# Gate and sample projections of a hybrid decoder step: from TensorE passes to elementwise sums on VectorE and GpSimd

## The chip, the cores and the metric

The kernel runs on all 8 cores of one Trainium2 chip, one program with different data on each. The metric is the device time in microseconds of the slowest core. Each core has a matrix engine (TensorE), three others that work elementwise (VectorE, ScalarE, GpSimd), and SyncE, whose queue here only starts transfers.

## The reference, cut to what matters

One layer, for a prompt of 1024 tokens and for 8 single sample tokens, each with a condition vector c:

```python
mod = silu(c) @ w_ada + b_ada                  # 1024 -> 3 x 1024
shift, scale, gate = split(mod, 3)
z = (x * (1 + scale) + shift) @ w_in           # all projections in one: cq, ckv, kr, g_mla, gq, gk, gv, glr, g_gla
mla = latent_attention(z) * silu(g_mla)        # 8 heads, latent keys, a paged cache for the samples
gla = rms_norm(gated_linear_attention(z)) * silu(g_gla)
y = layer_norm(alpha * x + gate * (concat(mla, gla) @ w_out))
```

The change concerns two matrix-vector products: `gate`, for the prompt's c and for the sample's, and the sample token's projections with w_in. All data is float32.

## The kernel before

Each core owns 128 of the 1024 prompt tokens and one sample token. It computes keys and latents of all 8 blocks of tokens itself, so that no core waits for another. Weights lie in SBUF as 8 slices of 128 input rows: slice k has the rows 128k to 128k+127 on the partitions and up to 1024 output columns.

The program is written out by hand: each engine has one list of instructions, in a fixed order, and semaphores join them. An instruction that waits holds up everything behind it on its engine, also on SyncE, whose list starts the loads. TensorE's list goes like this:

1. Modulation rows, and the projection of all blocks by the columns of w_a (`z_half`), up to 73 us.
2. The stage of the gates. For each block i, `gate(i)` on TensorE gives the decay's logits, VectorE's `gate_parts(i)` splits them, ScalarE takes a softplus, GpSimd's `log_decay(i)` makes la(i), TensorE's `suffix(i)` sums it over tokens, ScalarE's `suffix_decay(i)` exponentiates, and GpSimd's `decayed_keys(i)` scales the keys. Between them stand `own(0)` and `own(1)`, the own tokens' projections with w_c0 and w_c1.
3. `own(2)` with w_c2, then the key products with the tokens (the loop at L894 to L912), in exact high and low halves that ScalarE (`block_hi`, `keys_hi`) and VectorE (`block_lo`, `keys_lo`) make. Queued behind the first four pairs on VectorE is the sample's state, which signals `state_ready`; TensorE's sum of `s_sq` ahead of the key products waits for it. Attention's helpers and the sample's small products are dealt out over the loop (`between`).
4. `own(3)` with w_c3, `keys(p)` with `keys_out(p)` on ScalarE and VectorE (one half each, and both must have read a pair of banks before it is written again), the state S, and the scores of 8 heads.
5. The transposes of cache and weights (`cache_turned`, `weights_turned`), `weighted`, the output projection and the norm. PSUM banks go round in three pairs (`UNITS`); `take(name)` waits until the pair's earlier user was read.

The sample's projection is a pass over a weight matrix by `rows_of`: the sample's column of slice k is the stationary operand, 32 columns wide, slice k (512 columns) moves, and the four 32-row groups of the bank each collect two slices. ScalarE copies the bank out (`sample_part`, into `zsb`), and TensorE's `by_columns` adds the four rows and turns the result into columns:

```python
for k in range(KT):
    g = k % 4
    mm(banks[32 * g:32 * g + 32, bank, :], st[:, k, :], w[:, k, :], start=(k < 4), stop=(k >= 4))
```

There are four such passes, over w_c0 (between gate(0) and gate(1)), w_c1 (between suffix(2) and own(1)), w_c2 (in the key products) and w_c3 (ahead of own(3)), and a fifth over w_gate, 1024 columns wide, with both condition vectors and a bias, ahead of `sample_scores(0)`; two matmuls with `pick0` then spread the prompt's gate row over all partitions. w_c2 and w_c3 use the same buffer (RH), which later takes half of the keys; w_c0 lies where the key halves are written later; w_gate lies where w_out is loaded.

## Time and profile before

| | us |
|---|---|
| three runs | 295.39, 295.61, 273.46 |
| median | 295.39 |
| the profiled execution | 273.77 |
| its span on the slowest core (core 0) | 271.6 |
| spans of the 8 cores in it | 268.2 to 271.6 |
| TensorE busy, of the span | 241.8 |

The profile is of one execution. Its span runs from the first to the last instruction; 2.2 us of the time lie around it. A timeline row gives start, duration, engine, line, operation, output and inputs with their sizes (partitions x elements), the count, and in brackets the idle time before it and who ended it. A float32 matmul shows as two records, so a pass of 8 matmuls is x16. `128*32` is the stationary operand. Rows of one kind that follow each other are merged; successive TensorE pieces overlap by some hundredths of a microsecond. `s_RB`, `s_RH` and the like are buffers that several tensors share; `banks` is PSUM.

### The profile page before, as it was taken

To read this page: it belongs to the slowest core of one execution; us is meant where nothing else is said; L and a number is where in the kernel's file an instruction comes from. 1 tells how busy PE (TensorE), PEld (TensorE's weight loads), DVE (VectorE), ACT (ScalarE), POOL (GpSimd) and SP (SyncE) were. 2 spreads that over 40 slices of the span, in tenths; PEclk is the share of its full clock that TensorE was granted. 3 is DMA by queue.
4 is the path that set the end of the run, shared out by engine and by line. 5 is a ranking of instruction groups with operands and counts; after the bars stand their busy time and mean duration, and the time that the engine had idled before them with its cause. 6 is when DMAs were issued, how large, how long until landed. Compare 5 with 4: busy or idle time off the path is not lost.

```text
span 271.6 us, 4793 instructions; the slowest of 8 cores (268.2 to 271.6 us)
## 1 busy us (share of the span) xinstructions
PE 241.8 (89%) x1921; PEld 163.1 (60%) x1921; DVE 105.4 (39%) x243; ACT 97.4 (36%) x234; POOL 50.6 (19%) x105
## 2 busy tenths in 40 slices
PE   0349999998989989899999989999999999999980
PEld 0019689567824445557878974474554899973530
DVE  0024171226633311191066436237491534331156
ACT  1242260317147554654062031328692333200010
POOL 2000000006916168903072410002000000000000
PEclk9999999999979999999799999999999999999997
DMA  6999999789998930000007199619300994000002
GB/s 162 286 341 323 340 345 314 257 276 310 283 360 242 373 116 0 2 0 1 2 0 306 40 384 317 115 43 205 106 0 2 292 302 183 0 2 2 0 0 79
DMA packets 9431, 45.60 MB, mean 168 GB/s; under 512 B 1761, under 2 KB 2753, under 8 KB 7106
## 3 DMA queue, kind: packets, MB, share of 16 engines
q1 hardware_dynamic: 8594, 42.58, 49.9%
q0 software_dynamic: 448, 2.62, 2.6%
q8 instruction: 15, 0.25, 0.4%
q10 hardware_dynamic: 368, 0.10, 0.2%
q14 instruction: 6, 0.05, 0.1%
HBM read 43.37 MB, written 0.87 MB: 163 GB/s over the span
## 4 chain that ended last, share of the span: by engine, by line
PE 85%; DMA 6%; DVE 3%; ACT 3%; issue 1%; SPq 1%; DVEq 0%; ACTq 0%
PE banks L476 71%; PE banks L907 8%; PE banks L479 6%; DMA s_RW<-w_a 6%; SPq L377 1%; ACT s_RG L1217 1%; DVE s_RA L1930 1%; DVE s_RA_parts L1559 0%; ACT s_RA_parts L1217 0%; DVE s_ZA L1572 0%; ACT s_krT L1217 0%; DVE s_attT L1738 0%; DVE s_small L1921 0%; ACT s_junk L1217 0%; DVE s_RA L1919 0%
## 5 line engine op out<-in xcount | busy, mean ns | idle before, releaser
L476 PE MATMUL banks<-s_RA_parts,s_RH_parts 128*128 128x432 f32 x192 | 42.4, 378 | 4.6 <-DVE s_RA_parts L1559 3.7
L476 PEld LDWEIGHTS banks<-s_RA_parts,s_RH_parts 128*128 128x128 f32 x192 | 37.5, 199 | 9.2 <-issue 6.5
L1545 DVE TENSOR_TENSOR s_RH_parts<-s_RX,s_RH_parts 128x512 fp32r<-128x512 f32 x16 | 10.5, 688 | 34.0 <-ACT s_RH_parts L1217 34.0
L907 PE MATMUL banks<-s_RB_parts,s_RA_parts 128*128 128x256 f32 x112 | 23.6, 309 | 0.0
L907 PEld LDWEIGHTS banks<-s_RB_parts,s_RA_parts 128*128 128x128 f32 x112 | 18.3, 200 | 1.4 <-issue 1.0
L1217 ACT ACTIVATE s_RA<-banks 128x128 f32<-128x128 f32 (+4 forms) x17 | 7.5, 445 | 26.8 <-PE banks L476 26.8
L1217 ACT ACTIVATE s_RG<-banks 128x512 f32<-128x512 f32 (+2 forms) x20 | 8.8, 458 | 22.8 <-PE banks L476 15.5
L907 PE MATMUL banks<-s_RB_parts,s_RX_parts 128*128 128x256 f32 x56 | 16.3, 291 | 0.0
L476 PE MATMUL banks<-s_RH,s_ZA 128*128 128x128 f32 x128 | 15.8, 277 | 0.3 <-ACT s_RA L1217 0.3
L476 PE MATMUL banks<-s_RA,s_cs 128*32 128x512 f32 x32 | 5.8, 830 | 11.5 <-ACT s_cs L1217 9.3
L476 PEld LDWEIGHTS banks<-s_RH,s_ZA 128*128 128x128 f32 x128 | 14.9, 192 | 0.6 <-issue 0.6
L476 PE MATMUL banks<-s_RB,s_hO 128*128 128x512 f32 x32 | 15.2, 599 | 0.0
L476 PE MATMUL banks<-s_RB,s_qt_mix 128*128 128x512 f32 x32 | 14.7, 602 | 0.0
L476 PE MATMUL banks<-s_RH,s_hO 128*128 128x512 f32 x32 | 14.3, 595 | 0.0
L1217 ACT ACTIVATE s_RH_parts<-s_RX 128x512 fp32r<-128x512 f32 x16 | 9.3, 621 | 9.6 <-DMA s_RX<-x_T 7.5
L1087 POOL TENSOR_TENSOR s_rtmp<-s_ZA,s_rope 128x16 f32<-128x16 f32 x8 | 2.3, 285 | 49.8 <-DVE s_ZA L1572 49.2
L1217 ACT ACTIVATE s_RH<-banks 128x512 f32<-128x512 f32 (+1 forms) x10 | 6.8, 682 | 12.4 <-PE banks L479 9.8
L907 PEld LDWEIGHTS banks<-s_RB_parts,s_RX_parts 128*128 128x128 f32 x56 | 11.2, 200 | 0.0
L1217 ACT ACTIVATE s_ZA<-banks 128x512 f32<-128x512 f32 (+1 forms) x4 | 2.3, 581 | 22.5 <-PE banks L476 22.5
L476 PE MATMUL banks<-s_RB,s_st 128*32 128x512 f32 x64 | 9.1, 705 | 1.1 <-DVE s_ZA L1572 0.8
L476 PEld LDWEIGHTS banks<-s_RH,s_hO 128*128 128x128 f32 x32 | 6.0, 190 | 6.6 <-issue 6.2
L1738 DVE COPY_PREDICATED s_attT<-s_mask,banks 128x512 f32<-128x512 uint8 x8 | 5.9, 736 | 10.2 <-PE banks L476 10.2
(266 smaller groups left out, 416.8 us busy)
## 6 DMA issues: line engine op xcount, KB each, us to landing
s_RA<-w_scale SPq DMA_DIRECT2D x4, 1024.0 KB, 14.7
s_RX<-x_T SPq DMA_DIRECT2D x8, 512.0 KB, 24.9
s_RB<-w_shift SPq DMA_DIRECT2D x4, 1024.0 KB, 27.9
s_RB<-w_c SPq DMA_DIRECT2D x2, 2048.0 KB, 14.1
s_RX<-x_tok SPq DMA_DIRECT2D x8, 512.0 KB, 18.8
s_RH<-w_c SPq DMA_DIRECT2D x2, 2048.0 KB, 14.5
s_RB<-w_gatec SPq DMA_DIRECT2D x2, 2048.0 KB, 13.1
s_RB<-w_out SPq DMA_DIRECT2D x2, 2048.0 KB, 14.5
```

The source lines that it names most:

```text
L377: sp.dma_start(dst, src).then_inc(S(name), 16)
L476: return nc.tensor.matmul(out, lhsT, rhs, start=start, stop=stop)
L479: return nc.tensor.transpose(out, v, ident[0:n, 0:n])
L907: last = nc.tensor.matmul(out, v, w, start=(first and n == 0), stop=(i == T - 1 and k % 2 == 1 and n == 2), skip_group_check=True)
L1087: g.tensor_tensor(rtmp[:, 0, 0:hf], kr[:, hf:ROPE], rope[:, i, 1, 0:hf], ALU.mult)
L1217: return nc.scalar.activation(out, in_, func, **more)
L1545: v.tensor_tensor(hT_lo[:, u % 4], x_half(i, half), hT_hi[:, u % 4], ALU.subtract).then_inc(S("U_lo"), 1)
L1738: v.copy_predicated(attT[:], mask[:, lv, :].unsqueeze(1).unsqueeze(1).to_broadcast([P, 2, 2, P]), banks[:, 0:2, 0:256].rearrange("p b (h i ...
L1930: step(v.scalar_tensor_tensor(out=res[:, c], in0=res[:, c], scalar=bag[:, 0:1], in1=g_ln[:, c], op0=ALU.subtract, op1=ALU.mult))
```

## The change

The sum over the 8 slices is taken elementwise: each slice is multiplied by its 128 values of the condition or of the sample's h, one per partition, and added up; only then does TensorE sum over the 128 partitions, with a matrix of ones. The engines share the work:

- VectorE: the samples' sums over w_c0 and w_c1 (8 terms each, 512 wide; a term is one fused operation), in pieces among gate_parts(1) to the first key subtraction, and the sample's gate (8 terms, 1024 wide): four ahead of `keys_out(0)`, the others among the bank copies.
- GpSimd: the sums over w_c2 and w_c3 (a product and an addition per term, 512 wide), the first behind the last decayed keys, the second ahead of the gathers of the cache, and the prompt's gate (1024 wide) behind the gathers, with the product of sgg in its middle.
- TensorE: the five passes go. Two matmuls of 512 columns and 32 small ones for the gate stay, now behind `weights_turned(2)`.
- ScalarE: the four copies of `sample_part` and one half of the gate row's copy go.
- SyncE: the load of w_c3 waits for GpSimd's first sum, the second broadcast of krT for its second, w_out for both gate sums (its first half also for `gp_done`). The gate's bias is loaded as 128 equal rows and added at the end.

```diff
--- before.py
+++ after.py
-        rows_g, rows_y = cut(RA, 0, D), cut(RA, D, D)
+        gate_sum, rows_y = cut(RA, 0, D), cut(RA, D, D)
+        gate_term, s_gate_sum = cut(RA, 2560, D), w_gate[:, 0, :]
...
-        zsb = cut(RW, 0, 512)
+        s_sum = [cut(RW, 0, 512), sb("s_sum", [P, 512])[:]] * 2
+        s_term = {2: cut(RG, 2736, 512), 3: cut(RG, 3248, 512)}
...
             sp.wait_ge(S("own_done"), 3)
-            sp.wait_ge(S("pass_done"), 4)
+            sp.wait_ge(S("s_summed_pool"), 1)
             load(w_c[3], a["w_c3"], "w_c_in3")
             sp.wait_ge(S("KX_done"), T - 1)
...
             sp.wait_ge(S("own_done"), 4)
+            sp.wait_ge(S("s_summed_pool"), 2)
             load(KT_rope[1], krT[NOPE:QK, :].unsqueeze(1).to_broadcast([ROPE, 4, SEQ]), "kr_in1")
...
-            sp.wait_ge(S("gate_rows"), 1)
+            sp.wait_ge(S("KT_done"), 4)
+            load(gateP[:], a["b_ada_gate"].to_broadcast([P, D]), "b_gate_in")
+            sp.wait_ge(S("gate_summed"), KT)
+            sp.wait_ge(S("s_gate_summed"), KT)
             for half in (1, 0):
+                if half == 0:
+                    sp.wait_ge(S("gp_done"), 1)
                 load(w_out[:, 4 * half:4 * half + 4, :], a["w_out"][:, 4 * half:4 * half + 4, :], f"w_out_in{half}")
...
             pe.wait_ge(S("w_c_in0"), 16)
-            pe.wait_ge(S("zA_ready"), 7)
-            rows_of(2, st, w_c[0], 512).then_inc(S("pass_done"), 1)
             gate(1)
             T1(4)
...
             pe.wait_ge(S("w_c_in1"), 16)
-            pe.wait_ge(S("zsb_ready"), 1)
-            rows_of(2, st, w_c[1], 512).then_inc(S("pass_done"), 1)
             own(1, 1, range(0, 2))
             T1(7)
...
-            by_columns(small_columns(0), zsb, 4, fold_s).then_inc(S("s_folded"), 1)
+            pe.wait_ge(S("s_summed"), 1)
+            by_columns(small_columns(0), s_sum[0], 4, ones[:, 0:1]).then_inc(S("s_folded"), 1)
...
-            pe.wait_ge(S("zsb_ready"), 2)
+            pe.wait_ge(S("s_summed"), 2)
...
-                       (3, 0): [sample_turned], (3, 1): [lambda: pass_c(2, 2), lambda: queries_turned(0)],
+                       (3, 0): [sample_turned], (3, 1): [lambda: queries_turned(0)],
...
-            pass_c(3, 3)
             pe.wait_ge(S("kdb_ready"), 1)
-            by_columns(small_columns(64), zsb, 4, fold_s).then_inc(S("s_folded"), 1)
+            pe.wait_ge(S("s_summed_pool"), 1)
+            by_columns(small_columns(64), s_sum[2], 4, ones[:, 0:1]).then_inc(S("s_folded"), 1)
             pe.wait_ge(S("att_copied"), T)
...
-            pe.wait_ge(S("zsb_ready"), 4)
+            pe.wait_ge(S("s_summed_pool"), 2)
             pe.wait_ge(by_dve, at("s_gz"))
-            by_columns(small_columns(68), zsb, 4, fold_s).then_inc(S("s_folded"), 1)
+            by_columns(small_columns(68), s_sum[3], 4, ones[:, 0:1]).then_inc(S("s_folded"), 1)
...
-            take("gr")
-            for half in range(2):
-                pe.wait_ge(S(f"w_gate_in{half}"), 16)
-            pe.wait_ge(S("b_gate_in"), 16)
-            rows_of(pair("gr")[0], cs, w_gate, D, bias=krT).then_inc(S("gate_rows"), 1)
+            weights_turned(0)
             sample_scores(0)
-            take("gp")
-            read("gr")
-            for q in range(2):
-                mm(banks[:, pair("gp")[q], :], pick0, rows_g[:, 512 * q:512 * q + 512])
-            by_columns(small_columns(104), rows_g, KT, fold_s).then_inc(S("gp_done"), 1)
-            weights_turned(0)
             cache_turned(1, "a")
             weights_turned(1)
             cache_turned(1, "b")
             weighted(0)
             weights_turned(2)
+            take("gp")
+            pe.wait_ge(S("gate_summed"), KT)
+            for q in range(2):
+                mm(banks[:, pair("gp")[q], :], ones[:], gate_sum[:, 512 * q:512 * q + 512])
+            pe.wait_ge(S("s_gate_summed"), KT)
+            by_columns(small_columns(104), s_gate_sum, KT, ones[:, 0:1]).then_inc(S("gp_done"), 1)
             cache_turned(1, "c")
...
+            def sample_terms(c):
+                pool.wait_ge(S(f"w_c_in{c}"), 16)
+                for k in range(KT):
+                    w, scale = w_c[c][:, k, :], st[:, k, 1:2]
+                    if k == 0:
+                        step(g.tensor_scalar(s_sum[c], w, scale, None, ALU.mult))
+                        continue
+                    settle()
+                    step(g.tensor_scalar(s_term[c], w, scale, None, ALU.mult))
+                    settle()
+                    last = g.tensor_tensor(s_sum[c], s_sum[c], s_term[c], ALU.add)
+                    if k < KT - 1:
+                        step(last)
+                    else:
+                        last.then_inc(S("s_summed_pool"), 1)
+            pool.wait_ge(S("s_folded"), 2)
+            pool.wait_ge(S("gate_done"), T)
+            pool.wait_ge(S("zn_ready"), T)
+            sample_terms(2)
...
+            pool.wait_ge(by_pe, at("s_v_done"))
+            pool.wait_ge(S("cum_done"), 2)
+            sample_terms(3)
...
+            def gate_terms(ks):
+                for k in ks:
+                    pool.wait_ge(S(f"w_gate_in{k // 4}"), 16)
+                    if k == 0:
+                        pool.wait_ge(by_pe, at("s_q_done"))
+                        pool.wait_ge(S("q_done"), 2)
+                        pool.wait_ge(S("QT_done"), 2)
+                        g.tensor_scalar(gate_sum, w_gate[:, 0, :], cs[:, 0, 0:1], None, ALU.mult).then_inc(S("gate_summed"), 1)
+                        continue
+                    pool.wait_ge(S("gate_summed"), k)
+                    step(g.tensor_scalar(gate_term, w_gate[:, k, :], cs[:, k, 0:1], None, ALU.mult))
+                    settle()
+                    g.tensor_tensor(gate_sum, gate_sum, gate_term, ALU.add).then_inc(S("gate_summed"), 1)
+            gate_terms(range(4))
             pool.wait_ge(S("sgg_silu"), 1)
             pool.wait_ge(S("late_in"), 16 * 4)
             g.tensor_tensor(sgg[:], sgg[:], g_gla, ALU.mult).then_inc(S("sgg_gained"), 1)
 
-            pool.wait_ge(S("QT_done"), 2)
+            gate_terms(range(4, KT))
+            pool.wait_ge(S("gate_summed"), KT)
             g.memset(o_sb, 0.0).then_inc(S("o_zero"), 1)
...
+            def sample_terms(c, ks):
+                for k in ks:
+                    w = w_c[c][:, k, :]
+                    if k == 0:
+                        dve.wait_ge(S(f"w_c_in{c}"), 16)
+                        dve.wait_ge(S("pass_done"), 1)
+                        ins = v.tensor_scalar(s_sum[c], w, st[:, 0, 1:2], None, ALU.mult)
+                    else:
+                        settle()
+                        ins = v.scalar_tensor_tensor(out=s_sum[c], in0=w, scalar=st[:, k, 1:2], in1=s_sum[c], op0=ALU.mult, op1=ALU.add)
+                    if k < KT - 1:
+                        step(ins)
+                    else:
+                        ins.then_inc(S("s_summed"), 1)
             gate_parts(0)
             gate_parts(1)
             latent(5)
+            sample_terms(0, (0, 1))
             gate_parts(2)
+            sample_terms(0, (2,))
             gate_parts(3)
             latent(6)
+            sample_terms(0, (3, 4))
             gate_parts(4)
             latent(7)
+            sample_terms(0, (5, 6, 7))
...
+            sample_terms(1, (0, 1))
             gate_parts(6)
+            sample_terms(1, (2, 3))
...
+            sample_terms(1, (4, 5))
             gate_parts(7)
+            sample_terms(1, (6, 7))
...
+            def sample_gate_terms(ks):
+                for k in ks:
+                    dve.wait_ge(S(f"w_gate_in{k // 4}"), 16)
+                    if k == 0:
+                        dve.wait_ge(S("gate_summed"), 1)
+                        v.tensor_scalar(s_gate_sum, s_gate_sum, cs[:, 0, 1:2], None, ALU.mult).then_inc(S("s_gate_summed"), 1)
+                    else:
+                        dve.wait_ge(S("s_gate_summed"), k)
+                        v.scalar_tensor_tensor(out=s_gate_sum, in0=w_gate[:, k, :], scalar=cs[:, k, 1:2], in1=s_gate_sum, op0=ALU.mult,
+                                               op1=ALU.add).then_inc(S("s_gate_summed"), 1)
+            sample_gate_terms(range(4))
...
-            dve.wait_ge(S("gate_rows"), 1)
-            v.tensor_copy(rows_g[:, 512:D], banks[:, pair("gr")[1], :]).then_inc(pair_free("gr"), 1)
-            dve.wait_ge(S("gp_done"), 1)
-            v.tensor_copy(s_gate, sm(104, KT))
-            v.tensor_copy(gateP[:], wide("gp")).then_inc(pair_free("gp"), 1)
+            sample_gate_terms((4, 5))
             weights_out(0)
             cache_out(1, "a")
+            sample_gate_terms((6,))
             reciprocals(1)
             weights_out(1)
+            sample_gate_terms((7,))
             cache_out(1, "b")
             weights_out(2)
+            dve.wait_ge(S("gp_done"), 1)
+            dve.wait_ge(S("b_gate_in"), 16)
+            v.tensor_tensor(s_gate, sm(104, KT), by_slice(2)[:, :, 0], ALU.add)
+            v.tensor_tensor(gateP[:], wide("gp"), gateP[:], ALU.add).then_inc(pair_free("gp"), 1)
             dve.wait_ge(S("gT_done"), 1)
```

In the pieces below, `[waits ...]` names the semaphores that a row waits for, and `xN` counts equal rows. Line numbers of the changed kernel differ from those of the kernel before.

"""
The order of instructions at three places. First VectorE from the query's normalisation (cqn) to the first key subtraction; `s_RG` holds the gate's halves, `s_zT` the sample's columns. Before:

```order
L1653 SCALAR_TENSOR_TENSOR s_RA<-banks,s_rstd,s_RW 128x256 [waits late_in,rq_ready]
L1589 TENSOR_SCALAR s_RG<-banks 128x256 [waits zn_ready,la_ready,gate_done]
L1591 SCALAR_TENSOR_TENSOR s_RG<-s_RG,banks 128x256 [waits chain_d]
L1658 COPY s_zT<-banks 128x4 [waits sample_by_dve,s_folded]
L1660 TENSOR_TENSOR s_small<-s_zT 128x2 [waits chain_d]
L1661 TENSOR_TENSOR s_small<-s_zT 128x1
L1589 TENSOR_SCALAR s_RG<-banks 128x256 [waits zn_ready,la_ready,gate_done]
L1591 SCALAR_TENSOR_TENSOR s_RG<-s_RG,banks 128x256 [waits chain_d]
L1672 TENSOR_TENSOR s_RB_parts<-s_ZA,s_RB_parts 128x256 [waits kd_hi_ready]
```

Now, where `s_s_sum` and `s_RB` are the sum and the weights w_c1:

```order
L1685 SCALAR_TENSOR_TENSOR s_RA<-banks,s_rstd,s_RW 128x256 [waits late_in,rq_ready]
L1658 TENSOR_SCALAR s_s_sum<-s_RB,s_st 128x512 [waits pass_done,w_c_in1]
L1661 SCALAR_TENSOR_TENSOR s_s_sum<-s_RB,s_st,s_s_sum 128x512 [waits chain_d]
L1602 TENSOR_SCALAR s_RG<-banks 128x256 [waits zn_ready,la_ready,gate_done]
L1604 SCALAR_TENSOR_TENSOR s_RG<-s_RG,banks 128x256 [waits chain_d]
L1661 SCALAR_TENSOR_TENSOR s_s_sum<-s_RB,s_st,s_s_sum 128x512 [waits chain_d] x2
L1692 COPY s_zT<-banks 128x4 [waits sample_by_dve,s_folded]
L1694 TENSOR_TENSOR s_small<-s_zT 128x2 [waits chain_d]
L1695 TENSOR_TENSOR s_small<-s_zT 128x1
L1661 SCALAR_TENSOR_TENSOR s_s_sum<-s_RB,s_st,s_s_sum 128x512 [waits chain_d] x2
L1602 TENSOR_SCALAR s_RG<-banks 128x256 [waits zn_ready,la_ready,gate_done]
L1604 SCALAR_TENSOR_TENSOR s_RG<-s_RG,banks 128x256 [waits chain_d]
```

The eight terms of w_c1 (a product and seven fused ones) have moved in ahead of, between and behind the last two gate parts; the last two are behind this piece, ahead of the first key subtraction.

GpSimd behind the last decayed keys. Before, the rotation of q follows the key sum directly:

```order
L1115 TENSOR_TENSOR s_ZA<-s_ZA,s_RG 128x256 [waits E_ready]
L1125 TENSOR_TENSOR s_kdsum<-s_kdsum,s_ZA 128x256 [waits chain_p,kd_ready]
L1166 TENSOR_TENSOR s_rtmp<-s_RA,s_rope 128x8x16 [waits kr_ready,q_copied]
L1167 TENSOR_TENSOR s_rtmp<-s_RA,s_rope 128x8x16
L1169 TENSOR_TENSOR s_RA<-s_RA,s_rope 128x8x32 [waits chain_p]
```

Now eight products and seven additions stand between them (`s_RH` is w_c2, `s_RW` the sum, `s_RG` the product); the piece shows the first and the last of them:

```order
L1099 TENSOR_TENSOR s_ZA<-s_ZA,s_RG 128x256 [waits E_ready]
L1109 TENSOR_TENSOR s_kdsum<-s_kdsum,s_ZA 128x256 [waits chain_p,kd_ready]
L1151 TENSOR_SCALAR s_RW<-s_RH,s_st 128x512 [waits zn_ready,w_c_in2,gate_done,s_folded]
L1154 TENSOR_SCALAR s_RG<-s_RH,s_st 128x512 [waits chain_p]
L1156 TENSOR_TENSOR s_RW<-s_RW,s_RG 128x512 [waits chain_p]
...
L1154 TENSOR_SCALAR s_RG<-s_RH,s_st 128x512 [waits chain_p]
L1156 TENSOR_TENSOR s_RW<-s_RW,s_RG 128x512 [waits chain_p]
L1171 TENSOR_TENSOR s_rtmp<-s_RA,s_rope 128x8x16 [waits kr_ready,q_copied]
L1172 TENSOR_TENSOR s_rtmp<-s_RA,s_rope 128x8x16
```

So a chain of 15 instructions now lies ahead of the rotation and of all that follows it on GpSimd.

VectorE at the keys: `s_RG` is KHT, `s_RA` the keys of the first four heads. Before:

```order
L1756 COPY s_zT<-banks 128x4 [waits s_folded]
L1760 SCALAR_TENSOR_TENSOR s_RG<-s_RG,s_sh 128x256 [waits KHT_half,kdb_ready]
L1760 SCALAR_TENSOR_TENSOR s_RG<-s_RG,s_sh 128x256 [waits KHT_half] x7
L1764 COPY s_RA<-banks 64x1024 [waits KT_done] x2
L1772 SCALAR_TENSOR_TENSOR s_la<-s_RA,s_dec_last,banks 128x128 [waits qb_ready,Sin_ready]
```

Now:

```order
L1793 COPY s_zT<-banks 128x4 [waits s_folded]
L1797 SCALAR_TENSOR_TENSOR s_RG<-s_RG,s_sh 128x256 [waits KHT_half,kdb_ready]
L1797 SCALAR_TENSOR_TENSOR s_RG<-s_RG,s_sh 128x256 [waits KHT_half] x7
L1803 TENSOR_SCALAR s_RB<-s_RB,s_cs 128x1024 [waits gate_summed,w_gate_in0]
L1806 SCALAR_TENSOR_TENSOR s_RB<-s_RB,s_cs 128x1024 [waits s_gate_summed,w_gate_in0] x3
L1814 COPY s_RA<-banks 64x1024 [waits KT_done] x2
L1822 SCALAR_TENSOR_TENSOR s_la<-s_RA,s_dec_last,banks 128x128 [waits qb_ready,Sin_ready]
```

Four gate terms, 1024 wide, stand ahead of the first two copies of keys, and the first of them waits for GpSimd.

## Rows read from the trace of the kernel before

**Rows 1.** The page: busy time of each engine, and the chain that ended last, by engine.
```profile
PE 241.8 (89%) x1921; PEld 163.1 (60%) x1921; DVE 105.4 (39%) x243; ACT 97.4 (36%) x234; POOL 50.6 (19%) x105
...
PE 85%; DMA 6%; DVE 3%; ACT 3%; issue 1%; SPq 1%; DVEq 0%; ACTq 0%
```

**Rows 2.** TensorE's timeline: start us, us, instruction, count, idle time before it.
```profile
76.92 3.51 PE L476 MATMUL banks<-s_RB,s_st 128*32 128x512 f32 x16 [0.81 <-DVE s_ZA L1572]
...
80.36 0.70 PE L476 MATMUL banks<-s_w_gu,s_RG 64*128 64x256 f32 x2
...
94.54 1.92 PE L476 MATMUL banks<-s_RB,s_st 128*32 128x512 f32 x16
...
163.31 1.92 PE L476 MATMUL banks<-s_RH,s_st 128*32 128x512 f32 x16
...
203.34 1.90 PE L476 MATMUL banks<-s_krT,s_ones 1*32 1x512 f32 x4
...
205.17 3.68 PE L476 MATMUL banks<-s_RB,s_cs 128*32 128x512 f32 x32
```

**Rows 3.** Timelines of VectorE, TensorE and GpSimd in the stage of the gates.
```profile
77.65 0.42 DVE L1591 SCALAR_TENSOR_TENSOR s_RG<-s_RG,banks 128x256 f32<-128x256 f32 x1
...
99.45 0.70 PE L476 MATMUL banks<-s_w_gu,s_RG 64*128 64x256 f32 x2 [0.75 <-ACT s_krT L1217]
...
110.69 0.72 POOL L1100 TENSOR_TENSOR s_RG<-s_RG 128x256 f32<-128x256 f32 x1 [0.17 <-POOL s_kdsum L1122]
...
112.43 0.70 PE L476 MATMUL banks<-s_RG,s_cst 128*128 128x256 f32 x2
```

**Rows 4.** Timelines of GpSimd and VectorE where both run at once, and once alone.
```profile
70.31 1.97 POOL L1139 TENSOR_TENSOR s_hO<-s_hO,s_sh 128x1024 f32<-128x1024 f32 x1
...
70.44 1.99 DVE L1580 SCALAR_TENSOR_TENSOR s_ZA<-s_ZA,s_rstd,s_g_kv 128x128 f32<-128x128 f32 x1
...
114.41 0.95 DVE L1672 TENSOR_TENSOR s_RB_parts<-s_ZA,s_RB_parts 128x256 fp32r<-128x256 f32 x1 [8.98 <-ACT s_RB_parts L1217]
...
115.35 1.67 DVE L1667 TENSOR_TENSOR s_RX_parts<-s_RX,s_RA_parts 128x1024 fp32r<-128x1024 f32 x1
...
117.29 1.21 DVE L1667 TENSOR_TENSOR s_RX_parts<-s_RX,s_RA_parts 128x1024 fp32r<-128x1024 f32 x1
...
141.34 1.34 DVE L1667 TENSOR_TENSOR s_RX_parts<-s_RX,s_RA_parts 128x1024 fp32r<-128x1024 f32 x1
...
141.56 1.30 POOL L1178 TENSOR_TENSOR s_RG<-s_RG 128x64 f32<-128x64 f32 x1
```

**Rows 5.** Timelines of VectorE and GpSimd: three operations by which sizes are priced.
```profile
261.23 0.69 DVE L1919 SCALAR_TENSOR_TENSOR s_RA<-s_RX,s_RA 128x512 f32<-128x512 f32 x1
...
187.15 1.27 POOL L1193 TENSOR_TENSOR s_sgg<-s_sgg,s_RW 128x512 f32<-128x512 f32 x1 [30.19 <-ACT s_sgg L1217]
...
72.23 1.09 POOL L1141 CAST s_mask<-s_RG 128x1024 uint8<-128x1024 f32 x1
```

**Rows 6.** Timelines of VectorE and TensorE where the sample's state is made.
```profile
122.14 0.61 DVE L1687 SCALAR_TENSOR_TENSOR s_RW<-banks,s_zT,s_RW 128x128 f32<-128x128 f32 x2
...
122.84 0.34 PE L476 MATMUL banks<-s_small,s_ones 128*128 128x3 f32 x2
```

**Rows 7.** Windows: stretch, length, busy us (instructions) of each engine, PEclk, DMA share, GB/s.
```profile
76.00:80.00 4.00, 3.19 (x17) 0.68 (x16) 2.04 (x5) 1.35 (x7) 0.00 (x0) 0.59 1.01 376
```

**Rows 8.** Timelines at the keys, and the transfers of w_gatec by tile.
```profile
163.41 0.42 DVE L1754 COPY s_RG<-banks 128x256 f32<-128x256 f32 x1
...
174.32 1.23 DVE L1764 COPY s_RA<-banks 64x1024 f32<-64x1024 f32 x1 [5.39 <-PE banks L476]
...
180.37 3.70 PE L476 MATMUL banks<-s_ckvT,s_RW 128*128 128x512 f32 x8
...
L377 SPq DMA_DIRECT2D s_RB<-w_gatec x2: 333/336/340, 160.5 to 180.1; - x2
...
DMA to landing us min/median/max: 10.7/13.1/15.6
```

40 lines of the change are left out of this document (8 added, 32 removed).

## The prediction, before the run

> **What bounds the kernel now.** I read the page first: TensorE is busy for 241.8 of 271.6 us, and the chain that ended last runs over TensorE for 85% of the span, while VectorE is busy for 105.4 us and GpSimd for 50.6 [rows 1]. So a microsecond taken from TensorE's queue is worth a microsecond where no other engine ends just after it, and nothing where one does. Next I read TensorE's timeline around the passes that go, then the timelines of VectorE, ScalarE and GpSimd beside it, to see who ends next, and last the windows for the granted clock. The sum is made against the profiled execution, 273.8 us. That is the level of the lowest run shown (273.46); the median of the three, 295.39, lies 21.6 above it, and I take nothing from that difference.
>
> **What TensorE loses.** Each sample pass is 16 matmul records and 1.92 us long, of which 0.07 overlaps the next piece; the first runs at half clock and takes 3.51. The gate rows are a bias piece of 1.90 and a pass of 3.68 [rows 2]. In all 3.44 + 1.85 + 1.85 + 1.78 + 5.4 = 14.3 us. How much of it is on the path differs by place.
>
> First pass. It ends at 80.36, where gate(1) starts [rows 2]. gate(1) needs VectorE's gate_parts(0), which ends at 77.65 + 0.42 = 78.07 [rows 3]. So gate(1) can move up by 2.2 us and no more. The clock is at 0.59 in 76 to 80 us, behind a stretch in which TensorE kept stopping [rows 7]. What moves up into it runs slower. I take **-2.1** (ends -2.7 and -1).
>
> Second pass. It stands between suffix(2) and gate(6), and TensorE idles for 0.75 us at 99.45 with the pass in place, waiting for ScalarE [rows 3]. That wait hangs on GpSimd and ScalarE work behind suffix(2), which the change doesn't shorten. Without the pass TensorE idles 2.6 us instead of 0.75. **0** (ends -0.8 and +1.5, the latter if the clock falls in the longer gap, as it did at 76).
>
> Third pass, between two blocks of key products: TensorE is busy ahead of it and behind it: **-1.85**. Its replacement is the first sum on GpSimd, from about 116 to 138 us with VectorE's turns in it. The rotation of q and the Xk products are queued behind that sum and wait for ScalarE's es anyway, so TensorE doesn't see it there.
>
> Fourth pass (at 163.31): behind it stands a fold that needs VectorE's copy of kdb, which ends at 163.41 + 0.42 = 163.83 [rows 8], hidden under the pass so far. **-1.2**.
>
> **What the other engines get.** VectorE: two sums of eight 512-wide terms at 0.69 us each [rows 5], 10.8 us, and eight 1024-wide ones at 1.2 us, from the 1024-wide subtraction [rows 4], 9.7 us. GpSimd has no fused form here, so a slice is a product and an addition: the addition costs 1.27 us at 512 wide, the product is bounded by the one-input cast, 1.09 us for 1024 [rows 5], so about 0.6 for 512. With 0.1 us between chained ones a 512-wide sum is 8 x 0.6 + 7 x 1.27 + 1.4 = 15.1 us, and there are two. A 1024-wide addition is 1.97 us where one operand is broadcast [rows 4] and 2.37 by the slope from 0.72 at 256 wide [rows 3] to 1.27 at 512, so the gate sum is 8 x 1.09 + 7 x 2.37 + 1.4 = 26.7 us. GpSimd goes from 51 to 108 us busy, VectorE from 105 to 126. Both have the room as a share of the span. The question is where they collide.
>
> They do collide. A VectorE operation 128 wide with two SBUF inputs, started at 70.44, took 1.99 us beside a GpSimd addition from 70.31 to 72.28. At 114.41 a 256-wide subtraction took 0.95, the 1024-wide one behind it 1.67, and the next of that size, with GpSimd quiet, 1.21. The other way round, a 64-wide GpSimd operation took 1.30 us beside a VectorE one of 1.34 [rows 4]. So the two take turns, one whole instruction at a time.
>
> The page SBUF - State Buffer of the Trainium skill, section "Who interferes with whom", says that such operations share a port pair which one of them holds for its whole instruction. Read strictly, each of VectorE's operations in the stage of the state (below) would wait for a full GpSimd one, and the sum would be 283 us in place of 279; the rows at 141 us, where VectorE lost only 0.13 us on an operation, keep me lower.
>
> **Stage 99 to 113.** TensorE's suffix(7) at 112.43 needs GpSimd's la(7), which starts at 110.69 and takes 0.72, so it is ready 1.0 us ahead [rows 3]. Into this stage come the eight terms of the second sum, between gate_parts(5) and the key subtractions, and GpSimd is nearly gapless there. Six or seven collisions of up to 0.69 us put la(7) back by 2.5 to 4 us, less the 1.0 of slack. **+2** (0 to +3.5).
>
> **Stage 113 to 123.** This is the term that I trust most and that costs most. TensorE's first matmul behind own(2) is the sum of s_sq at 122.84; it waits for state_ready, and VectorE gives that at 122.14 + 0.61 = 122.75 [rows 6]. There is no slack at all. VectorE gets there through four pairs of subtractions (256 and 1024 wide) and four small products. Until now GpSimd stops early in that stretch; now it goes straight into its first 512-wide sum, products of 0.6 and additions of 1.27. VectorE waits for one or two of them in each of the last three pairs, 1.3 us a pair, and once or twice at the products: 3.9 + 1.1 = **+5** (0 if VectorE keeps its turn from one operation to the next; 9.3 if the six subtractions and the four products each wait for a full GpSimd one, 10 x 0.93). TensorE then stands still for 5 us, and the one long pause that the trace shows was followed by about 4 us at half clock. **+1.5** (0 to +2).
>
> **Keys.** At 180.37 TensorE begins keys(2) into banks that VectorE's keys_out(0) must have emptied; it did that at 174.32. The change puts four gate terms ahead of keys_out(0). They wait for the first half of w_gatec, issued at 160.5 and landing 10.7 us later, at 171.2 [rows 8], and for GpSimd's first product, 1.1 us more. From 172.3 VectorE does 0.6 + 3 x 1.2 us and gives way to GpSimd's 1.09, 2.37 and 1.09: until about 181.7, and keys_out(0) ends at 182.9. TensorE, 1.2 us early by the fourth pass, wants keys(2) at 179.2: **+3.8** (0 to +8, the latter if the half takes the 15.6 us of the second one, since the gathers of the cache now come behind GpSimd's second sum and share the DMA engines with it). With its clock **+0.8**.
>
> **Gate rows.** They go at 203.3: **-5.3**. The last four VectorE terms stand among the bank copies. Two of them, ahead of the first copy of transposed weights, take 2.4 us and some 2 us of waiting; cache_turned(1, b) needs that copy's banks, and 2.2 us of TensorE's work hide part of it. **+2.3** (0 to +5.3). SyncE's new waits hold up what is queued behind them: w_c3 waits for GpSimd's first sum and the second key broadcast, with the second half of w_gatec behind it, for the second. By my count those sums end no later than what the two loads waited for until now, TensorE's third pass and own(3), so they cost nothing. w_out is loaded behind both gate sums, some 4 us later than it was; its readers come 30 us behind. Nothing.
>
> **Sum.** 273.8 - 2.1 + 0 - 1.85 - 1.2 + 2 + 5 + 1.5 + 3.8 + 0.8 - 5.3 + 2.3 = **278.7 us**, 1.8% slower. From no change, this kernel's measurement can tell about 2%: below 268.3 or above 279.2 us.
>
> **The rivals.**
> A, the work hides: VectorE keeps its turns and both sums fit into idle time. For it: both engines are idle for over half of the span, and the terms are placed where VectorE waited. Against it: the zero slack at 122.84 and the durations of rows 4. It gives 273.8 - 2.1 - 1.85 - 1.2 - 5.3 = 263.3, with a microsecond or two of waits 265. This is the side of faster. It decides in one place: if state_ready comes within a microsecond of TensorE, it holds.
> B, full turns and a late weight half: every VectorE operation waits for a GpSimd one, +9 in place of +5, and the gate terms start at 176 in place of 171, +3 more: 286 us. For it: 0.95 us for a 256-wide subtraction, where a 512-wide operation alone is 0.69, and 1.99 for a 128-wide one. Against it: the cheap turn at 141.
> C, only one wait bites: collisions stay at about a microsecond in the stage of the state, but keys(2) still waits; 278.7 - 5 - 1.5 - 1 = 271 us, no difference that can be told.
>
> **Chances.** The forecast's own case, 275 to 283 us, 0.45; A 0.20; B 0.22; C 0.13. Slower by over 2%: B and about half of the forecast's case, less a little, 0.42. Faster: A, 0.20. Within 2%: 0.38. Range 266 to 286: it takes in most of A and of B. The forecast's own range is 274 to 283.
>
> **What would show it.** Right: TensorE idles 3 to 7 us just ahead of its first x_hi matmul, released by the state operation of VectorE, and the subtractions (L1704 there) last well over 1.21 us; TensorE idles 2 to 6 us ahead of keys(2), released by VectorE's copy; GpSimd is busy for about 105 us. Wrong: subtractions at 1.21 us beside GpSimd's sum; suffix(7) not behind GpSimd; no idle time at keys(2); or GpSimd's products and additions at other lengths than 0.6 and 1.27 us. The forecast fails altogether if GpSimd's first sum isn't under way while VectorE splits the keys.

## The result, and the profile after

The changed kernel takes 287.68 us, median of four runs (286.65 to 288.28). Against the undisturbed runs of the kernel before (273.46 and 273.59) the ratio is 1.051, 95% interval 1.046 to 1.057: 14 us slower. The forecast was 278.7 us, 1.8% slower, with a range to 286: the sign was right, the loss nearly three times as large as forecast, and the time lies outside the range. Many executions of both kernels have cores of one or both dies at a lower granted clock; below, spans are medians over the cores whose mean granted clock was above 0.92 ("undisturbed"), a ratio is given only where whole executions are free of the others, and the medians of the kernel before are 269.7 to 270.2 us in every set. A time of the whole kernel is that of its slowest core and lies about 4 us above such a median (4.6 in the changed kernel).

The page of the profile after (287.70 us, span 285.7, core 7) beside [rows 1]:
```profile
PE 237.6 (83%) x1821; PEld 163.5 (57%) x1821; DVE 139.6 (49%) x266; ACT 94.9 (33%) x229; POOL 140.6 (49%) x150
...
PE 52%; POOL 23%; DVE 8%; issue 7%; DMA 6%; ACT 2%; SPq 1%; DVEq 0%; POOLq 0%; ACTq 0%
...
L1154 POOL TENSOR_SCALAR s_RG<-s_RH,s_st 128x512 f32<-128x512 f32 x14 | 23.1, 1647 | 1.4
L1209 POOL TENSOR_SCALAR s_RA<-s_RB,s_cs 128x1024 f32<-128x1024 f32 x7 | 22.0, 3146 | 1.0 <-POOL s_RA L1211 0.9
...
L1211 POOL TENSOR_TENSOR s_RA<-s_RA 128x1024 f32<-128x1024 f32 x7 | 17.0, 2424 | 0.6
...
L1806 DVE SCALAR_TENSOR_TENSOR s_RB<-s_RB,s_cs 128x1024 f32<-128x1024 f32 x7 | 14.8, 2118 | 0.4
```
TensorE lost 100 instructions but only 4.2 us of busy time: what is left ran slower. GpSimd is busy for 140.6 us, not the 108 of the forecast, and 23% of the chain now lies on it. Its additions are as priced (2.42 for 2.37). Its products are not: 1.65 and 3.15 us, against 0.6 and 1.09.

TensorE's timeline after, at the rows that answer to [rows 2, 3, 6 and 8] (the core starts its pass over w_a at 58.92, 1.26 us behind the core shown of before):
```profile
79.48 0.67 PE L483 MATMUL banks<-s_w_gu,s_RG 64*128 64x256 f32 x2 [2.11 <-DVE s_RG L1604]
...
101.37 0.93 PE L483 MATMUL banks<-s_w_gu,s_RG 64*128 64x256 f32 x2 [2.30 <-ACT s_krT L1241]
...
129.16 0.58 PE L483 MATMUL banks<-s_small,s_ones 128*128 128x3 f32 x2 [2.59 <-DVE s_RW L1724]
...
148.57 0.61 PE L486 MATMUL banks<-s_cst,s_RA 128*96 128x128 f32 x4 [0.84 <-POOL s_RA L1176]
...
195.01 6.50 PE L483 MATMUL banks<-s_ckvT,s_RW 128*128 128x512 f32 x8 [7.54 <-DVE s_RA L1814]
```
At each place where a pass was taken out, or where another engine was loaded, there is now a pause, and behind each of the longer ones the clock falls to its lower level for a while. keys(2) takes 6.50 us where it took 3.70 [rows 8]. The windows (columns as in rows 7) show it behind gate(1) and at keys(2):
```profile
78.00:84.00 6.00, 4.52 (x11) 1.88 (x11) 3.56 (x9) 2.94 (x10) 2.00 (x3) 0.77 0.98 329
84.00:90.00 6.00, 6.00 (x14) 2.41 (x13) 2.63 (x7) 2.55 (x10) 2.54 (x7) 0.66 0.80 211
...
195.00:202.00 7.00, 6.99 (x10) 3.09 (x11) 3.45 (x6) 1.47 (x2) 6.66 (x4) 0.59 0.34 124
```
Where the time went, as the start of five rows of TensorE's timeline counted from the start of the w_a pass, medians over the undisturbed cores of one profiled run each (own_only and the others are explained below; us):

| | gate(6) | s_sq | turned queries | keys(2) | s_yrows | last, span |
|---|---|---|---|---|---|---|
| before | 40.2 | 63.6 | 82.6 | 121.6 | 185.1 | 270.1 |
| after | 40.8 | 68.6 | 88.1 | 134.8 | 197.7 | 283.1 |
| own_only | 40.8 | 68.5 | 88.2 | 127.4 | 191.0 | 275.6 |
| filler | 39.8 | 66.6 | 86.2 | 125.0 | 188.5 | 273.6 |
| pool_one | 40.8 | 66.8 | 83.8 | 122.1 | 185.6 | 270.4 |
| gate_only | 40.2 | 63.6 | 82.6 | 125.1 | 188.1 | 273.3 |
| gate_both_one | 40.2 | 63.6 | 82.6 | 121.3 | 179.6 | 265.6 |
| v_3 | 40.2 | 63.6 | 80.6 | 119.6 | 183.9 | 269.0 |

(s_yrows is the pass over w_out at 243.89 of before.) After minus before: +0.6 to gate(6), +4.4 from there to s_sq, +0.5 to the turned queries, +7.7 to keys(2), -0.6 to the pass over w_out, +0.4 behind it.

### The profile page after: what moved, and what is told of

It is laid out like the page before. It is cut to its first block, busy times and chain, and to the rows that moved or that the text cites. A ratio compares the mean times of both kernels' runs of the same rounds, so it can differ in the third digit from the quotient of the medians.

```text
span 285.7 us, 4673 instructions; the slowest of 8 cores (281.5 to 285.7 us)
## 1 busy us (share of the span) xinstructions
PE 237.6 (83%) x1821; PEld 163.5 (57%) x1821; DVE 139.6 (49%) x266; ACT 94.9 (33%) x229; POOL 140.6 (49%) x150
## 4 chain that ended last, share of the span: by engine, by line
PE 52%; POOL 23%; DVE 8%; issue 7%; DMA 6%; ACT 2%; SPq 1%; DVEq 0%; POOLq 0%; ACTq 0%
PE banks L483 49%; POOL s_RG L1154 8%; DMA s_RW<-w_a 6%; POOL s_s_sum L1156 3%; POOL s_RW L1156 3%; DVE s_RB L1806 3%; PE banks L486 3%; POOL s_RG L1183 2%; POOL s_RA L1206 1%; POOL s_RW L1151 1%; SPq L379 1%; POOL s_RX L1197 1%; DVE s_ZA L1585 1%; DVE s_RG L1842 1%; POOL s_s_sum L1151 1%
## 5 line engine op out<-in xcount | busy, mean ns | idle before, releaser
L1558 DVE TENSOR_TENSOR s_RH_parts<-s_RX,s_RH_parts 128x512 fp32r<-128x512 f32 x16 | 10.5, 689 | 35.5 <-ACT s_RH_parts L1241 35.5
L895 PE MATMUL banks<-s_RB_parts,s_RA_parts 128*128 128x256 f32 x112 | 24.7, 319 | 0.0
L1154 POOL TENSOR_SCALAR s_RG<-s_RH,s_st 128x512 f32<-128x512 f32 x14 | 23.1, 1647 | 1.4
L1209 POOL TENSOR_SCALAR s_RA<-s_RB,s_cs 128x1024 f32<-128x1024 f32 x7 | 22.0, 3146 | 1.0 <-POOL s_RA L1211 0.9
L895 PEld LDWEIGHTS banks<-s_RB_parts,s_RA_parts 128*128 128x128 f32 x112 | 19.3, 211 | 1.4 <-issue 1.0
L483 PE MATMUL banks<-s_RB,s_hO 128*128 128x512 f32 x32 | 18.4, 706 | 0.0
L1211 POOL TENSOR_TENSOR s_RA<-s_RA 128x1024 f32<-128x1024 f32 x7 | 17.0, 2424 | 0.6
L483 PE MATMUL banks<-s_ckvT,s_RW 128*128 128x512 f32 x16 | 10.1, 791 | 7.5 <-DVE s_RA L1814 7.5
L1806 DVE SCALAR_TENSOR_TENSOR s_RB<-s_RB,s_cs 128x1024 f32<-128x1024 f32 x7 | 14.8, 2118 | 0.4
L483 PE MATMUL banks<-s_RB,s_qt_mix 128*128 128x512 f32 x32 | 14.7, 602 | 0.0
L1241 ACT ACTIVATE s_RA<-banks 128x128 f32<-128x128 f32 (+4 forms) x16 | 6.9, 435 | 23.1 <-PE banks L483 23.1
L1241 ACT ACTIVATE s_RH_parts<-s_RX 128x512 fp32r<-128x512 f32 x16 | 9.3, 621 | 11.5 <-DMA s_RX<-x_T 9.4
## 6 DMA issues: line engine op xcount, KB each, us to landing
s_RA<-w_scale SPq DMA_DIRECT2D x4, 1024.0 KB, 15.1
```

Source lines behind the costliest of these rows:

```text
L483: return nc.tensor.matmul(out, lhsT, rhs, start=start, stop=stop)
L895: last = nc.tensor.matmul(out, v, w, start=(first and n == 0), stop=(i == T - 1 and k % 2 == 1 and n == 2), skip_group_check=True)
L1154: step(g.tensor_scalar(s_term[c], w, scale, None, ALU.mult))
L1209: step(g.tensor_scalar(gate_term, w_gate[:, k, :], cs[:, k, 0:1], None, ALU.mult))
L1211: g.tensor_tensor(gate_sum, gate_sum, gate_term, ALU.add).then_inc(S("gate_summed"), 1)
L1241: return nc.scalar.activation(out, in_, func, **more)
```

## The experiments

### The two parts alone, and two suspected prices

**own_only** undoes the gate's part of the diff, **gate_only** the own side's.
```diff
 own_only: after, with
+            rows_of(pair("gr")[0], cs, w_gate, D, bias=krT).then_inc(S("gate_rows"), 1)
-            gate_terms(range(4))
-            sample_gate_terms(range(4))
...
 gate_only: after, with
+            rows_of(2, st, w_c[0], 512).then_inc(S("pass_done"), 1)
...
-            sample_terms(2)
-            sample_terms(3)
```


> The own-side sums as in the changed kernel, the gate's rows as before the change. If the loss is made in two stages, the state (GpSimd's first sum of 24 us) and keys(2) (gate terms behind GpSimd's second sum), this kernel keeps the first and loses the second: TensorE reaches keys(2) some 5 to 6 us later than before, with no wait there, and the time is about 279.5 us, ratio 1.02. Rival, that the gate's part makes all of the loss: 273 us or less, ratio 1.00 or under. Rival, that the own-side part makes all: 286 us or more, ratio 1.045.

> The gate's sums as in the changed kernel, the four own-side passes on TensorE. If the gate terms are late in the changed kernel only because GpSimd's own-side sums stand ahead of them, they start here behind the landing of the first half of the weights at about 172 us and GpSimd's product of 2.8 us: VectorE is through its four at about 183, keys(2) waits some 3 us, and the 5.3 us of the gate's rows come back at least in part: 271 to 275 us, ratio 0.99 to 1.005. Rival, that VectorE's gate terms cost as much there wherever GpSimd stands: keys(2) waits 7 us or more, 280 us, ratio 1.025.

own_only: 275.9 us (18 of 40 cores) beside 269.9 of before, +6.0. gate_only: 273.1, +3.2, keys(2) behind a pause of 3.6 us (1.8 to 4.6 over the cores). Both are as the theory of two stages had them. The median hides one cost of gate_only: its one execution with all cores undisturbed took 282.8 us, since on core 1, where the second half of w_gatec landed 19.7 us after its issue, TensorE waited 5.0 us for GpSimd's gate sum. By the medians the two parts make 9.2, and the change makes 13.1.

**keys_first** moves four VectorE terms; **product_tt** changes the form of GpSimd's products.
```diff
 keys_first
-            sample_gate_terms(range(4))
             for h in range(3, H):
                 masked(h)
+                if h < 7:
+                    sample_gate_terms((h - 3,))
 product_tt
-step(g.tensor_scalar(s_term[c], w, scale, None, ALU.mult))
+step(g.tensor_tensor(s_term[c], w, scale.to_broadcast([P, 512]), ALU.mult))
```


> The changed kernel with the first four of VectorE's gate terms behind the score copies of heads 3 to 6 instead of ahead of the first copy of the keys. If the wait at keys(2) and the half clock behind it are its own price, 7.5 and 2.8 us go: 277 to 279 us, ratio 1.015. Rival, that the sum of the gate is late anyway by GpSimd (its last term ends at 228 us) and TensorE waits for it at the gate's sum over partitions, or for VectorE at the scores: 284 us or more, ratio 1.04 or more.

> The changed kernel with GpSimd's products as a tensor by tensor multiplication whose second input is the scale broadcast along the row. If the long product (1.56 us at 512 wide, 2.84 at 1024) belongs to the scalar form, it takes 1.0 to 1.3 us and 2.0 to 2.4 here, GpSimd is through its own-side sums 5 to 8 us earlier and keys(2) starts 5 to 8 us earlier: 280 to 283 us, ratio 1.03. Rival, that the price is that of a product on GpSimd in any form: the same durations and 287 us, ratio 1.05.

keys_first: 281.4 us (14 cores), 1.7 less than the changed kernel's 283.1 and not 10. The pause at keys(2) is gone, and in its place TensorE waits 2.1 and 2.4 us for VectorE behind the scores and 0.9 for GpSimd's last gate addition. The time lies between the two cases; the waits are those of the rival.

product_tt: both expectations fell. The products did get shorter (mean 1.29 and 2.12 us), and the kernel took 314.02 us (313.54 to 314.89), 297.8 on its undisturbed cores (12 of 32), which is the number to set beside 283.1. GpSimd and VectorE in the stage of the state, first the changed kernel, then product_tt:
```profile
121.58 2.79 POOL L1151 TENSOR_SCALAR s_RW<-s_RH,s_st 128x512 f32<-128x512 f32 x1
...
136.83 1.56 POOL L1154 TENSOR_SCALAR s_RG<-s_RH,s_st 128x512 f32<-128x512 f32 x1
...
122.60 0.41 DVE L1709 TENSOR_TENSOR s_RB_parts<-s_ZA,s_RB_parts 128x256 fp32r<-128x256 f32 x1
122.93 1.62 DVE L1704 TENSOR_TENSOR s_RX_parts<-s_RX,s_RA_parts 128x1024 fp32r<-128x1024 f32 x1
...
126.39 1.50 DVE L1718 TENSOR_SCALAR s_RW<-s_RW,s_small 128x128 f32<-128x128 f32 x2
```
```profile
120.56 1.90 POOL L1154 TENSOR_TENSOR s_RG<-s_RH,s_st 128x512 f32<-128x512 f32 x1
...
122.54 1.33 POOL L1156 TENSOR_TENSOR s_RW<-s_RW,s_RG 128x512 f32<-128x512 f32 x1
...
130.70 1.04 POOL L1154 TENSOR_TENSOR s_RG<-s_RH,s_st 128x512 f32<-128x512 f32 x1
...
121.48 1.26 DVE L1709 TENSOR_TENSOR s_RB_parts<-s_ZA,s_RB_parts 128x256 fp32r<-128x256 f32 x1
122.66 2.28 DVE L1704 TENSOR_TENSOR s_RX_parts<-s_RX,s_RA_parts 128x1024 fp32r<-128x1024 f32 x1
```
With VectorE quiet the scalar form takes 1.56 us and the broadcast form 1.04. But beside the scalar form VectorE's 256-wide subtraction keeps its 0.41 us and the 1024-wide one takes 1.62 for 1.21, GpSimd paying with 2.79 for 1.56; in product_tt they take 1.26 and 2.28, which is 0.42 + 0.84 and 1.21 + 1.07: the first waits out most of a product (1.04 alone), the second most of the addition that started at 122.54 (1.27 alone). TensorE's pause ahead of s_sq went from 2.6 to 6.7 us, and that at keys(2) from 7.5 to 11.5. Beside the additions (two inputs each) VectorE pays in the changed kernel too: two 128-wide products took 1.50 us where they took 0.47 before. The Trainium skill, SBUF - State Buffer, "Who interferes with whom", has a VectorE instruction with two SBUF inputs contend with any GpSimd instruction that reads SBUF. By the rows it holds fully for GpSimd's tensor by tensor form and only in part for its scalar form.

### Where the own side's 6 us come from

**filler** puts two passes back on TensorE, unread; **pool_one** and **v_one** leave out 14 products with their additions on GpSimd, or 14 terms on VectorE; **own_both_one** leaves out both; **pool_late** holds the first sum of GpSimd back. All are own_only otherwise.
```diff
 filler
+            rows_of(2, st, w_c[0], 512)
             gate(1)
...
+            rows_of(2, st, w_c[1], 512)
             own(1, 1, range(0, 2))
 pool_one (v_one the same on VectorE)
-                for k in range(KT):
+                g.tensor_scalar(s_sum[c], w_c[c][:, 0, :], st[:, 0, 1:2], None, ALU.mult).then_inc(S("s_summed_pool"), 1)
 pool_late
+            pool.wait_ge(by_dve, at("state_ready", 2))
             sample_terms(2)
```


> own_only with the first two sample passes back at their places on TensorE, with nobody reading what they give; VectorE's sums stay. In own_only TensorE stands still for 2.1 us ahead of gate(1) and for 2.3 us ahead of gate(6), and some 3 us of work behind each pause run at half clock. If the passes had filled waiting time, they cost nothing here, the pauses shrink below 1 us, the half clock behind them goes, and this kernel is as fast as own_only or 1 to 2 us faster: undisturbed cores at 274 to 276 us (own_only: 275.9). Rival, that TensorE is the bound there and the removed passes were a gain: 3.8 us slower than own_only, 279.7 us.

> own_only with each of GpSimd's two sums cut to its first product, so 14 products and 14 additions are left out. If VectorE is late at the state because it takes turns with GpSimd, the pause of 2.6 us ahead of the sum of s_sq and the half clock behind it go, and so do the waits of 0.8 us at the turned queries and the attention: undisturbed cores at 269.5 to 271.5 us, 4.5 to 6.5 under own_only's 275.9. Rival, that VectorE comes late by its own second sum and not by GpSimd: the pause stays over 1.5 us and the time falls by under 2 us, 274 us or more.

> own_only with each of VectorE's two sums cut to its first product (14 terms left out), GpSimd's whole. If VectorE's terms fit into its idle time and the state's delay is GpSimd's alone, the time stays at 275 to 276 us and the pause ahead of the sum of s_sq at 2 us or more. Rival, that the 10.9 us of terms stand ahead of the key subtractions and make them late: the pause shrinks by half or more and undisturbed cores fall to 273 us or under.

> own_only with GpSimd's first sum waiting until VectorE has given the state (state_ready). If the pause of 2.6 us ahead of the sum of s_sq is made by taking turns with that sum, it falls below 1 us as in pool_one (0.83); the sum then ends 3 to 6 us later, and the wait at the turned queries grows from 0.8 to 4 to 7 us, which takes the gain back: undisturbed cores at 275 to 279 us. Rival, that turn taking is not the cause: the pause stays above 2 us.

> own_only with all four own-side sums cut to their first product, so TensorE has lost four passes (9.1 us) and the other engines have got four products. If the passes stood in waits that other engines set, and pauses bring the half clock, nothing or next to nothing is gained: undisturbed cores at 268.5 to 270.5 us against before's 270, with pauses above 2 us ahead of gate(1) and gate(6). Rival, the forecast's own count for freed passes (2.1 + 0 + 1.85 + 1.2): 265 us or less.

| | ratio, 95% interval | undisturbed cores (own_only 275.9) | pause ahead of s_sq |
|---|---|---|---|
| filler | 1.018, 1.014 to 1.022 | 274.1 | 2.59 |
| pool_one | 1.004, 1.001 to 1.007 | 271.4 | 0.83 |
| v_one | none | 274.6 | 2.44 |
| pool_late | 1.041, 1.039 to 1.044 | 282.6 | 0.19 |
| own_both_one | 1.003, 1.000 to 1.006 | 271.1 | 0.19 |

filler does 3.8 us more work on TensorE than own_only and is 1.8 us faster, as expected. gate(6) and the windows around it, own_only first, then filler:
```profile
97.19 0.70 PE L478 MATMUL banks<-s_w_gu,s_RG 64*128 64x256 f32 x2 [2.29 <-ACT s_krT L1227]
...
97.00:102.00 5.00, 4.81 (x10) 2.62 (x10) 3.36 (x7) 2.85 (x9) 2.05 (x3) 0.66 0.00 0
```
```profile
97.86 0.70 PE L478 MATMUL banks<-s_w_gu,s_RG 64*128 64x256 f32 x2 [0.76 <-ACT s_krT L1230]
...
97.00:102.00 5.00, 4.24 (x45) 2.37 (x44) 4.34 (x9) 3.49 (x12) 2.87 (x3) 1.00 0.34 124
```
The passes had stood in a wait. Without them the engine stands still and then works at a granted clock of 0.66. In own_both_one all four passes (8.9 us by the forecast's rows) are gone, nearly nothing stands in their place, and the kernel is not faster (0.3% slower, at the edge of its interval). The forecast's own count for the freed passes would have made it 265. By stretches of its trace, the third pass is a gain of 1.9 us there and the fourth one of 1.1; the first two cost 2.3 or more (gate(6) 0.6 us later on four cores and 1.4 to 1.6 on the others, 12.6 us from it to suffix(6) in place of 10.9), and on six of the eight cores own(3), behind a pause of 0.56 us, takes 8.6 to 8.8 us in place of 7.1.

pool_one gives the price of GpSimd's two sums: 4.5 of the 6.0 us, as expected. pool_late shows two of their ways. Once the first sum starts behind the state, the pause there is gone (0.19), so taking turns made it; but the rotation of q stands behind the sum in GpSimd's queue:
```profile
123.02 0.38 PE L478 MATMUL banks<-s_small,s_ones 128*128 128x3 f32 x2 [0.19 <-DVE s_RW L1713]
...
150.02 1.06 PE L481 MATMUL banks<-s_cst,s_RA 128*96 128x128 f32 x4 [9.72 <-POOL s_RA L1179]
```
That wait of 9.7 us was larger than I expected (4 to 7). v_one came out between its two cases: VectorE's 14 terms cost 1.3 us, and none of it at the state (s_sq at 68.5 us in both). Of the changed kernel's pauses, those at gate(1) and gate(6) are in own_both_one too (2.11 and 2.31 us), with neither sum running; so they are made by the passes that are gone.

### The gate's part, and why the two parts cost more than their sum

**after_pool_one** is the changed kernel with pool_one's cut. **gate_keys** is gate_only with keys_first's edit. **gate_v_one**, **gate_p_one** and **gate_both_one** are gate_only with VectorE's, GpSimd's or both gate sums cut to their first product (seven slices left out of each).

> The changed kernel with each of GpSimd's two own-side sums cut to its first product, the gate's sums whole. The parts alone cost 6.0 us (own side) and 3.2 us (gate), both together 13.1. If the 4 us above the sum are GpSimd's queue (its first gate product comes at 183 us behind the second sum, where the weights were there at 171), the pause at keys(2) falls from 7.5 to 3 to 4 us and the time to 271.4 + 3.2 = 274.6 us on undisturbed cores. Rival, that the extra 4 us come from VectorE: the pause stays at 6 us or more and the time above 277 us.

> gate_only with the first four of VectorE's gate terms behind the score copies of heads 3 to 6. gate_only's undisturbed cores are at 273.1 us, before's at 269.9, with a pause of 3.6 us at keys(2) and 2.8 us of half clock behind it. If these are the price of the place alone, both go and nothing follows: 266 to 268 us, faster than the kernel before by 1%, and the cores whose weights land late (280 us) are no longer late. Rival, that the terms are given back at the scores, where VectorE is nearly full (TensorE waits 2 us or more there): 269 to 271 us.

> gate_only with VectorE's gate sum cut to its first product (seven terms left out), GpSimd's whole. If the price of the gate part is VectorE's terms and not GpSimd's sum, the pause at keys(2) falls below 1 us, no half clock follows, and undisturbed cores stand at 265 to 267 us: 3 to 5 us under before's 270, the length of the gate's rows that left TensorE. Rival, that GpSimd's sum is what TensorE waits for: 271 us or more, with a pause released by GpSimd ahead of the gate's sum over partitions.

> gate_only with GpSimd's gate sum cut to its first product, VectorE's whole. If VectorE's 1024-wide fused terms take 2.1 us because they give way to GpSimd's, they take 1.2 to 1.3 us here, the pause at keys(2) falls from 3.6 to 1 us or less, no half clock follows, and undisturbed cores stand at 266 to 268 us. Rival, that 2.1 us is the term's own length: the pause stays at 3 us or more and the time at 271 us or more.

> gate_only with both gate sums cut to the first product. If the gate's rows are a true gain of TensorE where they stood (it is full from 195 to 232 us), their 5.3 us come back whole: undisturbed cores at 264 to 265.5 us. Rival, that other work bounds that stretch, the copies of the transposed weights or the cache: 267 us or more.

after_pool_one: 274.5 us, and the pause at keys(2) is 3.52 in place of 7.54 (2.8 to 5.8 over the cores). So the 4 us between the sum of the parts and the change hang on GpSimd's own-side sums: its first gate product ran at 183 us, behind the second of them, which ended at 178, and the gathers. The weights were not there at 171 in the changed kernel, as I had written, but at 180.4 to 180.8 on this core; GpSimd's queue held the product for 2.4 to 2.8 us more. VectorE waits for it:
```profile
186.22 0.75 DVE L1803 TENSOR_SCALAR s_RB<-s_RB,s_cs 128x1024 f32<-128x1024 f32 x1 [7.72 <-POOL s_RA L1206]
```
gate_keys: 273.2 us, as gate_only and above both cases. The pause at keys(2) is gone and comes back as 2.6, 1.5 and 0.6 us at the weights of the first heads, which wait for VectorE's score work.

gate_both_one: ratio 0.984 (0.981 to 0.988), 265.6 us. The gate's rows are a true 4.5 us of the time: TensorE is full there. gate_p_one: ratio 0.989 (0.984 to 0.994), 267.4 us. gate_v_one: 1.024 (1.020 to 1.028), 272.6 us; its first expectation fell. In gate_p_one one part of the expectation fell too: the pause at keys(2) is 0 to 2.6 us over the cores, 1.6 in the median, and three of the eight run keys(2) at the lower clock (5.40 us for 3.70). What is left of it stands behind the landing of the weights, GpSimd's one product of 2.85 us and VectorE's four terms. The rows that decide, VectorE's second to fourth gate term in gate_only and the same in gate_p_one, then TensorE at the gate's sum over partitions in gate_v_one:
```profile
174.27 6.63 DVE L1781 SCALAR_TENSOR_TENSOR s_RB<-s_RB,s_cs 128x1024 f32<-128x1024 f32 x3
```
```profile
176.27 4.06 DVE L1776 SCALAR_TENSOR_TENSOR s_RB<-s_RB,s_cs 128x1024 f32<-128x1024 f32 x3
```
```profile
216.71 3.50 PE L481 MATMUL banks<-s_RA,s_ones 128*128 128x512 f32 x4 [5.16 <-POOL s_RA L1201]
```
GpSimd's sum does harm twice: it stretches VectorE's terms from 1.3 to 2.1 us, which makes about half of the pause at keys(2), and with 45 us from its first to its last instruction (170.46 to 215.5 in gate_only) it ends behind the place where TensorE wants it. With one of the two taken out, the other stands there.

### Versions that might beat both

**v_34** is the kernel before with only the third and fourth pass summed on VectorE (fused), **v_3** with only the third, **gate_split** is gate_only with two of VectorE's terms moved and GpSimd's sum cut from eight slices to six.
```diff
 v_34 (v_3 without the last line)
-(3, 1): [lambda: pass_c(2, 2), lambda: queries_turned(0)]
+(3, 1): [lambda: queries_turned(0)]
+            sample_terms(2, range(KT))
+                sample_terms(3, slots.get(n, ()))
 gate_split
-            gate_terms(range(4, KT))
+            gate_terms((4, 5))
-            sample_gate_terms(range(4))
+            sample_gate_terms(range(2))
...
+            sample_gate_terms((2, 3))
...
+            own_gate_term(6)
+            own_gate_term(7)
```


> The kernel before with only its third and fourth sample passes taken from TensorE, both summed by VectorE in the fused form: the third in the 7 us in which VectorE waits for TensorE at 124.4, with GpSimd quiet, the fourth one or two terms at a time behind the attention copies. TensorE is full around the third pass and the terms fit into the gaps of 1.5 us: 1.85 us and 0.5 to 1.2 us less than before, ratio 0.988 to 0.992, undisturbed cores at 267 to 268 us where before's are at 270. Rival, that a pass taken out comes back as a wait here too (the terms make an attention copy late, w_c3 lands late): 270 us or more, ratio 1.00 or above.

> The kernel before with the third pass alone on VectorE, the fourth back on TensorE. In v_34 the turned queries came 2.0 us earlier than before, and that was gone by keys(2), with a pause of 1.6 us where the fourth pass had stood and half clock behind it on some cores. If the fourth pass filled a wait, the gain of the third stays here: keys(2) and the end 1.5 to 2 us earlier than before, counted from the pass over w_a, ratio 0.992 to 0.995. Rival, that the attention copies behind the third pass take the gain back whatever stands at the fourth: ratio 0.999 or more.

> gate_only, whole in its results, with the work placed by what the cut-down runs showed: two instead of four of VectorE's sample terms ahead of the first copy of the keys, two in its idle time of 3.9 us behind the score copy of head 2, and GpSimd's gate sum cut from eight slices to six, VectorE adding slices 6 and 7 in the fused form. If the gate's part is slow only by these two waits (3.6 us at keys(2) with 2.8 of half clock; GpSimd's sum ending at 212 to 216 us), both go and most of the 5.3 us come back: undisturbed cores at 266 to 268 us, ratio 0.985 to 0.993, faster than both kernels. Rival, that VectorE is too full for nine terms behind 187 us beside GpSimd: a new wait of 2 us or more at the scores or the turned weights, 269.5 us or more, ratio 0.998 or above.

v_34: ratio 1.0005 (0.9985 to 1.0026). The turned queries come 2.0 us earlier and nothing is left of it at keys(2): where the fourth pass stood, the fold now stands behind a pause (the trace says "issue"; it starts 0.1 us behind the end of VectorE's copy of kdb), and on five of the eight cores own(3) behind it runs partly at half clock.
```profile
162.42 0.43 PE L478 MATMUL banks<-s_ones,s_s_sum 128*32 128x1 f32 x32 [1.63 <-issue]
...
161.24 0.74 DVE L1694 SCALAR_TENSOR_TENSOR s_RW<-s_RH,s_st,s_RW 128x512 f32<-128x512 f32 x1
161.90 0.42 DVE L1767 COPY s_RG<-banks 128x256 f32<-128x256 f32 x1
```
That copy stands behind a term of this version's own sum. In the changed kernel VectorE has no terms there, and the pause is a third as long:
```profile
172.09 0.43 PE L483 MATMUL banks<-s_ones,s_RW 128*32 128x1 f32 x32 [0.57 <-issue]
```
From the attention piece ahead of the fourth pass's place to own(3) it is 3.40 us in before, 2.27 in the changed kernel and 3.34 to 3.52 in v_34, on every core of each. So the fourth pass was worth 1.1 us in the changed kernel, and v_34 lost that by its terms.
v_3 keeps the fourth pass and with it the gain: keys(2) 2.0 us and the pass over w_out 1.2 us earlier than before. Its ratio is 0.997 (0.994 to 1.000), at the edge of its interval, and smaller a gain than the 0.992 to 0.995 expected. gate_split: 1.007 (1.004 to 1.010), though its undisturbed cores stand at 269.6 beside 270.0. The pause at keys(2) is gone; new ones are 1.6 us for VectorE's gating of the heads, which itself waited for a GpSimd product behind the gate terms, and 2.4 us at the gate's sum over partitions:
```profile
194.42 5.42 PE L481 MATMUL banks<-s_RH,s_qt_mix 96*128 96x512 f32 x12 [1.60 <-DVE s_sgg L1857]
...
213.16 2.83 PE L481 MATMUL banks<-s_RA,s_ones 128*128 128x512 f32 x4 [2.38 <-DVE s_RA L1786]
```
On the core where the second half of w_gatec lands latest (19.1 us after its issue) the last wait is 4.2 us, and the slowest core sets the time. No version here beats the kernel before by more than a measurement tells.

## Why the prediction was wrong

The two largest new waits, at the state and at keys(2), are where the forecast put them; the sizes failed, and one mechanism was missed. By the stretches of the table, forecast against measured: to gate(6) -2.1 and +0.6; from there to s_sq +7 and +4.4; to the turned queries -0.35 and +0.5; to keys(2) +2.6 and +7.7; to the pass over w_out -2.2 and -0.6. The two steps that made the loss larger than forecast are the price of GpSimd's products, which by the estimate below made keys(2) late, and the first two passes. By its steps:

- **Prices.** "Product about 0.6 for 512, 1.09 for 1024" from the cast [rows 5] is the step that failed first: 1.56 and 2.84 us alone. A first sum of 24.2 us in place of 15.1 and 42 us of gate products and additions in place of 26.7 follow (2.9 + 22.0 + 17.0). GpSimd's additions (1.27, 2.35) and VectorE's terms alone (0.75, 1.29) were right. The cast writes one byte an element and takes no scalar operand; it was the wrong neighbour, and I had called it a bound from one side only. The two own-side sums together took 17.7 us more than priced; with that off, an estimate from the rows, GpSimd would have been free at 165.6, ahead of the weights.
- **First and second pass, -2.1 and 0.** Measured +0.6 together. gate(1) moved up by 2.15 us only against the core that the forecast had read. There the first pass stood at half clock (3.51 us); on the seven others of before it takes 1.92, as on core 1, and gate(1) moved up by 0.6:
```profile
74.89 1.92 PE L476 MATMUL banks<-s_RB,s_st 128*32 128x512 f32 x16 [0.81 <-DVE s_ZA L1572]
```
So 1.5 of the 2.1 us were one core's clock. The step also missed that the pass was what kept TensorE going: a pause of 2.1 us took its place, the following gates ran at a granted clock of 0.66 to 0.77, and a second pause of 2.3 us came at gate(6). Half clock stood only in the ends of the two ranges. filler and own_both_one show it.
- **Third and fourth pass, -1.85 and -1.2.** The third is right (v_3: 2.0 us at the turned queries). In the changed kernel it was paid back by the rotation behind GpSimd's sum, 0.84 us, which I had said TensorE does not see, and by attention waits of 1.24 us. The fourth is right too: 1.1 us from the attention piece to own(3) for the 1.2 forecast, with a pause of 0.57 at the fold.
- **Stage 99 to 113, +2.** The stretch from gate(6) to suffix(6) is 12.6 us in place of 10.9, but not by la(7) behind collisions: own_both_one has it too (97.11 to 109.72), with one term of each sum in place of eight. It is the lower clock behind the pause at gate(6). Size right, mechanism wrong.
- **Stage of the state, +5 and clock +1.5.** Pause at s_sq 2.6 us, with the granted clock at 0.86 from 122 to 134 us. gate(6) to s_sq costs 4.4 us in all, 1.7 of it the line above. The stretch of half clock I had taken from "the one long pause that the trace shows"; the rows don't show that: the longest pause of before's TensorE behind its first matmul, 3.21 us at 19.98, is followed by a granted clock of 1.00, and the low stretch at 76 us stood behind stops of 0.2 to 0.8. So the collisions were worth about half of my term, in the place and by the engine it named, and VectorE lost less than a full turn because the products are of the scalar form (product_tt with full turns: 6.7).
- **Keys, +3.8 and clock +0.8.** Measured 7.5 and 2.8 (6.50 for 3.70) on the core shown, 7.5 to 8.3 and 1.5 to 2.9 over the eight. 3.6 of the pause is as forecast (gate_only, where the weights set the start), but partly by luck: from GpSimd's first product to the end of VectorE's fourth term it is 10.4 us for the 10.5 worked out, with 2.85 in place of 1.1 for the product and 2.8 in place of 4.6 for the turns. The other 4 us come with GpSimd's own-side sums (after_pool_one): counted from the w_a pass its first gate product starts 11 us later than in gate_only (183.25 - 58.92 against 170.46 - 57.38), TensorE reaches keys(2) only some 6 us later. The term's upper end was tied to a late transfer, and it was a late engine.
- **Gate rows, -5.3 and +2.3 given back.** They are worth 5.2 us between keys(2) and the pass over w_out (58.3 in gate_both_one, 63.5 before). The changed kernel gained 0.6 there; 1.5 to 2.9 of the rest is keys(2)'s clock, counted above, so the terms gave back about 2 to 3 us, near the +2.3.

The range's top, rival B at 286, had full turns and a late weight half. Neither happened; the time went past it by a price, and by a cost of the freed passes, that no rival held open.

## What to carry to other kernels

Before a matmul is taken away, see what its engine waits for next. Of the four passes here the third and fourth were worth 1.9 and 1.1 us where they stood; the first two filled waits, and without them TensorE stood idle, came back at its lower clock and lost 2.3 us or more. Read a pass on more than one core before you price it: the first one was 3.51 us on the core shown and 1.92 on the seven others. Price an operation by a row of its own form; if there is none, measure it alone first, as every later term hangs on it. Where two engines get work side by side, place and price them together: taking one wait out showed the next in keys_first, gate_keys, gate_v_one and gate_split alike.

## What the runs showed of the hardware

- GpSimd's multiplication by a scalar held per partition takes 1.56 us at 128x512 and 2.84 at 128x1024 in fp32, longer than its addition of two tensors (1.27 and 2.35) and than a multiplication by the same scalar broadcast as a tensor (1.04 at 512).
- That slower form is the better neighbour: VectorE's 256-wide subtraction took 0.41 us beside it and 1.26 beside the broadcast form. Swapping one for the other made GpSimd 15 us less busy and the kernel slower: by 14.7 us on the cores that can be compared (297.8 for 283.1).
- The granted clock fell behind the pauses of 2.1, 2.3, 2.6 and 7.5 us of the changed kernel (to 0.59 to 0.77 in the windows behind the first two and the last), and not behind those of 0.75 at gate(6) in before and filler. It is not the pause alone. In before every core has about 3 us at the lower clock near 130 us with TensorE busy throughout; core 1, columns as in rows 7:
```profile
128.00:131.00 3.00, 3.00 (x14) 2.48 (x14) 0.45 (x4) 0.00 (x0) 0.00 (x0) 0.56 0.00 0
```
  In gate_split one of 2.38 us ahead of the gate's sum is followed by four matmuls in 1.96 us on one core, full speed, and in 2.83 on another. In before the first pass itself is at half clock on one core (3.51 us) and not on the seven others (1.92); why, stays open.
